# Identity products during the first tile loads, a halved last output tile, and a rearranged scaling of w_out

### What does this kernel compute?

```python
h = rmsnorm(x, norm_g)
proj = h @ w_in       # q, k, v, z_a, lr_f, lr_b, b_gate, c_gate, h_c, z_c
# A: gated linear attention, 4 heads (dk 128, dv 256), both directions
o = gla(q, k, v, g_f) + flip(gla_strict(flip(q), flip(k), flip(v), flip(g_b)))
o = o * rsqrt(mean(o * o, -1) + EPS) * gla_norm_g
y_a = o * silu(z_a)
# B: gated convolution of width 3 over 1024 channels
u = c_gate * h_c
y_c = b_gate * (conv3(u) + conv_b) * silu(z_c)
x = x + concat(y_a, y_c) @ w_out
out = rmsnorm(x, final_g)
```

### Which lines change?

Three places are changed. TensorE runs 48, 20, 24, 24 and 16 products of the identity with itself, into a bank that is not yet used, ahead of tiles 0 to 4. The last output tile is squared and summed by halves, the first while the second is not there yet, then multiplied by halves, and stored in two halves from two queues. Chunks 0 to 3 of w_out are scaled in slots 19, 22, 25 and 28 of head 2, and chunks 4 to 7 in rounds 1 to 4 of head 3; the store of a chunk and the load of the next one are issued a slot after the scaling, and the first chunk's load two slots ahead of it. The second load of scaled rows moves from round 4 to round 5 of head 3.

```diff
--- before.py
+++ after.py
@@ -20,7 +20,7 @@
 CONV_OFF = (OH, OC, OZC, OB)
 NCOL = 50
 CONV_BANK = (2, 3, 0, 1)
-SCALE_AT = (17, 19, 21, 23, 25, 27, 29)
+SCALE_AT = (19, 22, 25, 28)
 
 
 def build(S=4096):
@@ -238,6 +238,7 @@
         s_tss, s_tln, s_trstd = sem("tile_sumsq_done"), sem("tile_ln_done"), sem("tile_rstd_done")
         s_fin = sem("final_done")
         s_out = [sem("out_stored%d" % i) for i in range(3)]
+        s_left = sem("last_left_half_stored")
 
         def full(key):
             bank, no = fill_no[key]
@@ -298,8 +299,17 @@
                                        start=(k < 4), stop=(k >= 4))
                     ins.then_inc(full_s[b], 1)
 
+                def warm(n):
+
+                    for i in range(n):
+                        e.matmul(ps[:, 7, 0:128], lhsT=ident[:], rhs=ident[:], start=True, stop=True)
+
                 e.wait_ge(s_cst, 2)
                 for t in range(NT):
+                    if t < 4:
+                        warm((48, 20, 24, 24)[t])
+                    elif t == 4:
+                        warm(16)
                     if t >= 4:
                         if t % 4 == 0:
                             lowrank(t // 4 - 1)
@@ -676,8 +686,8 @@
                         decays(r)
                         vz_evac("vz_hi", r)
                         score_copy("A1", r - 1)
-                        if r == (NH - 1) * NG + 1:
-                            scale_w_out(7)
+                        if h == NH - 1 and r - r0 <= 4:
+                            scale_w_out(3 + r - r0)
                     r = r0 + NG - 1
                     v_evac("vz_lo", r)
                     score_copy("A0", r)
@@ -713,8 +723,22 @@
                     if n % 2 == 0 and n >= 4:
                         tile_rstd((n - 4) // 2)
                     out_rstd(hb + n)
-                for t in range(NT // 2 - 2, NT):
+                for t in range(NT // 2 - 2, NT - 1):
                     tile_rstd(t)
+
+                t = NT - 1
+                ss, lnv, rstd = tile_cols(t)
+                part = tile_cols(t - 1)[0]
+                e.wait_ge(*free(("out", 2 * t)))
+                e.activation(out=junk_r[:, 0:512], in_=r4[t % 3][:, 0:512], func=AF.Square, accum_out=part).then_inc(s_tss, 1)
+                e.wait_ge(s_tss, NT)
+                e.activation(out=part, in_=part, func=AF.Copy, bias=EPS, scale=1.0 / D).then_inc(s_tss, 1)
+                e.wait_ge(*free(("out", 2 * t + 1)))
+                e.activation(out=junk_r[:, 512:D], in_=r4[t % 3][:, 512:D], func=AF.Square, accum_out=ss).then_inc(s_tss, 1)
+                e.wait_ge(s_tss, NT + 2)
+                e.activation(out=lnv, in_=ss, func=AF.Ln, bias=part, scale=1.0 / D).then_inc(s_tln, 1)
+                e.wait_ge(s_tln, NT)
+                e.activation(out=rstd, in_=lnv, func=AF.Exp, scale=-0.5).then_inc(s_trstd, 1)
 
             @block.vector
             def _(e):
@@ -990,7 +1014,12 @@
                         y_evac(16 * NH - 1)
                     if i % 2 == 0:
                         final(i // 2 - 1)
-                final(NT - 1)
+                e.wait_ge(s_trstd, NT)
+                r = r4[(NT - 1) % 3]
+                for half in range(2):
+                    hs = slice(half * 512, (half + 1) * 512)
+                    e.scalar_tensor_tensor(out=r[:, hs], in0=r[:, hs], scalar=tile_cols(NT - 1)[2], in1=fg[:, hs],
+                                           op0=ALU.mult, op1=ALU.mult).then_inc(s_fin, 1)
 
             @block.gpsimd
             def _(e):
@@ -1154,10 +1183,14 @@
                         fwd_cast(NH - 1, n)
                     if n % 2 == 0 and n >= 6:
                         store_out((n - 6) // 2)
-                for t in range(NT // 2 - 3, NT):
+                for t in range(NT // 2 - 3, NT - 1):
                     store_out(t)
+                t = NT - 1
+                e.wait_ge(s_fin, NT + 1)
+                e.dma_start(out=out_d[t * 128:(t + 1) * 128, 512:D], in_=r4[t % 3][:, 512:D]).then_inc(s_out[t % 3], 16)
                 for i in range(3):
                     e.wait_ge(s_out[i], 16 * ((NT - i + 2) // 3))
+                e.wait_ge(s_left, 16)
 
             @block.sync
             def _(e):
@@ -1241,7 +1274,7 @@
 
                     e.wait_ge(*full(("vz_lo", (NH - 1) * NG + 2 + j)))
                     for i in range(2):
-                        e.wait_ge(s_wost[i], 64)
+                        e.wait_ge(s_wost[i], 32 * (j + 1))
                     e.dma_start(out=wo[:, wo_at(4 * j):wo_at(4 * j) + 4, :], in_=wos_d[:, 4 * j:4 * j + 4, :]).then_inc(s_wol[j], 16)
 
                 def load_yt(g):
@@ -1270,13 +1303,15 @@
                         transpose_y(h * NT - 2)
                         transpose_y(h * NT - 1)
                     for r in range(r0, r0 + NG - 2):
+                        if h == NH - 1 and 1 <= r - r0 <= 4:
+                            keep_w_out(3 + r - r0)
+                            if r - r0 < 4:
+                                stage_w_out(4 + r - r0)
                         store_t2(r)
                         if h and r == r0:
                             store_y(h * NG - 1)
-                        if h == NH - 1 and r == r0 + 1:
-                            keep_w_out(7)
-                        if h == NH - 1 and r - r0 in (3, 4):
-                            load_wo(r - r0 - 3)
+                        if h == NH - 1 and r - r0 in (3, 5):
+                            load_wo((r - r0 - 3) // 2)
                     if h < NH - 1:
                         for n in range(NT):
                             if 0 < n < NT - 1:
@@ -1288,13 +1323,12 @@
                             if n % 4 == 2 and n >= 6:
                                 store_y(h * NG + (n - 6) // 4)
                             if h == NH - 2:
-                                if n == SCALE_AT[0] - 1:
+                                if n == SCALE_AT[0] - 2:
                                     stage_w_out(0)
-                                if n in SCALE_AT:
-                                    c = SCALE_AT.index(n)
+                                if n - 1 in SCALE_AT:
+                                    c = SCALE_AT.index(n - 1)
                                     keep_w_out(c)
-                                    if c + 1 < 8:
-                                        stage_w_out(c + 1)
+                                    stage_w_out(c + 1)
                         for p in range(first_part(h, NT - 1), first_part(h, NT)):
                             store_after(p)
 
@@ -1311,6 +1345,9 @@
                         load_x4(n // 2 + 1)
                     if n % 8 == 2 and n // 8 + 1 < NG and n >= 10:
                         load_yt(n // 8 + 1)
+                t = NT - 1
+                e.wait_ge(s_fin, NT)
+                e.dma_start(out=out_d[t * 128:(t + 1) * 128, 0:512], in_=r4[t % 3][:, 0:512]).then_inc(s_left, 16)
     return nc
 
 
```

### What does the profiler show before the change?

How to read it: one execution, slowest core, us unless ns; L and a number is a source line. 1 busy time by engine, 2 the same in 40 slices (tenths; PEclk the granted TensorE clock), 3 DMA queues, 4 the chain that set the end, 5 groups by cost and what they waited for, 6 DMA issues and landing times.

```text
span 1190.0 us, 23214 instructions; the slowest of 8 cores (1183.7 to 1190.0 us)
## 1 busy us (share of the span) xinstructions
PE 1145.9 (96%) x6192; PEld 561.8 (47%) x6192; DVE 772.4 (65%) x1257; ACT 694.3 (58%) x1551; POOL 448.3 (38%) x687
## 2 busy tenths in 40 slices
PE   4899999999999999999999999999899999999995
PEld 2454444445544444554544445544344555554442
DVE  3588777766766767667677676755767655554333
ACT  5788667765555777555567765556777534442221
POOL 3133243236555232565543336544333422320000
PEclk9899999999999999999999999999999999999998
DMA  8667233106353100383511007546374647767762
GB/s 187 175 165 170 53 70 69 45 19 105 83 112 81 67 37 36 41 137 95 115 50 63 37 19 110 109 135 175 105 115 122 185 142 234 213 216 225 252 202 86
DMA packets 95727, 138.59 MB, mean 116 GB/s; under 512 B 36592, under 2 KB 69616, under 8 KB 95344
## 3 DMA queue, kind: packets, MB, share of 16 engines
q1 hardware_dynamic: 80320, 103.35, 30.5%
q0 software_dynamic: 15280, 33.76, 15.7%
HBM read 101.61 MB, written 46.14 MB: 124 GB/s over the span
## 4 chain that ended last, share of the span: by engine, by line
PE 84%; DMA 5%; DVE 3%; ACT 2%; issue 2%; SPq 2%; POOL 1%; DVEq 0%; ACTq 0%; POOLq 0%
PE ps L284 29%; PE ps L356 19%; PE ps L409 17%; PE ps L395 5%; PE ps L389 4%; DMA xt<-x 2%; DMA r<-w_out 2%; PE ps L442 1%; SPq L1219 1%; PE ps L333 1%; PE ps L328 1%; PE ps L496 1%; PE ps L312 1%; PE ps L331 1%; DMA wc<-w_cv 1%
## 5 line engine op out<-in xcount | busy, mean ns | idle before, releaser
L284 PE MATMUL ps<-hT,wc 128*128 128x512 bf16 x2048 | 468.6, 382 | 2.4 <-DMA wc<-w_cv 2.4
L284 PEld LDWEIGHTS ps<-hT,wc 128*128 128x128 bf16 x2048 | 199.0, 98 | 221.5 <-issue 11.9
L409 PE MATMUL ps<-whd,hT 128*128 128x512 bf16 x1024 | 230.8, 379 | 0.8 <-DVE t2r L833 0.8
L356 PE MATMUL ps<-wo,yt 128*128 128x512 bf16 x896 | 204.3, 379 | 0.0
L1099 POOL TENSOR_SCALAR sf<-T,Dall 128x256 bf16<-128x256 f32 x124 | 114.0, 919 | 173.7 <-DVE T L879 160.1
L409 PEld LDWEIGHTS ps<-whd,hT 128*128 128x128 bf16 x1024 | 99.0, 98 | 117.8 <-issue 9.1
L1091 POOL TENSOR_SCALAR sbs<-T,Dall 128x256 bf16<-128x256 f32 x124 | 113.0, 922 | 76.1 <-DVE T L860 74.5
L1063 POOL TENSOR_TENSOR yc<-t,sgz 128x512 bf16<-128x512 f32 x64 | 86.7, 1355 | 140.0 <-DVE t L750 140.0
L356 PEld LDWEIGHTS ps<-wo,yt 128*128 128x128 bf16 x896 | 87.6, 98 | 98.1
L545 ACT ACTIVATE junk_o<-ps 128x256 bf16<-128x256 f32 x128 | 48.7, 380 | 108.4 <-PE ps L333 100.7
L734 DVE TENSOR_TENSOR sgz<-ps,sgz 128x512 f32<-128x512 f32 x64 | 44.3, 692 | 102.1 <-ACT sgz L567 100.4
(11 more groups left out here) (103 smaller groups left out, 1776.1 us busy)
## 6 DMA issues: line engine op xcount, KB each, us to landing
xt<-x SPq DMA_DIRECT2D x32, 512.0 KB, 7.1
x<-x SPq DMA_DIRECT2D x32, 512.0 KB, 7.0
out<-r POOLq DMA_DIRECT2D x32, 512.0 KB, 5.4
t_scratch<-t2r SPq DMA_DIRECT2D x24, 512.0 KB, 2.8
t2r<-t_scratch SPq DMA_DIRECT2D x24, 512.0 KB, 4.8
wc<-w_cv POOLq DMA_DIRECT2D x32, 256.0 KB, 6.6
yT_scratch<-yc SPq DMA_DIRECT2D x64, 128.0 KB, 2.5
yt<-yT_scratch SPq DMA_DIRECT2D x16, 512.0 KB, 8.5
```

The lines of the kernel that those rows point to most:

```text
L284: ins = e.matmul(ps[:, b, :], lhsT=wc[c % 2][:, part, k, :], rhs=hT[:, g, k, :], start=(k == 0), stop=(k == KC - 1))
L356: ins = e.matmul(ps[:, b, :], lhsT=lhsT, rhs=wo[:, wo_at(c), half * 512:(half + 1) * 512], start=(c == 8), stop=(c == 7))
L409: ins = e.matmul(ps[:, b + j, :], lhsT=hT[:, group_of(r), k, tt * 128:(tt + 1) * 128], rhs=whd[:, k, 256:768], start=(k == 0), stop=(k == ...
```

### How fast was the old version?

| | |
|---|---|
| time, median of 3 runs (us) | 1191.56 |
| lowest and highest run (us) | 1190.01 and 1347.94 |
| the profiled execution's own time (us) | 1191.59 |
| span of its slowest core (us) | 1190.0 |
| spans of the 8 cores (us) | 1183.7 to 1190.0 |
| TensorE products busy, share of the span | 1145.9 us, 96% |
| VectorE busy | 772.4 us, 65% |
| ScalarE busy | 694.3 us, 58% |
| GpSimd busy | 448.3 us, 38% |

### What was expected?

TensorE was taken to bound the kernel almost everywhere, so only its waits could be won. The sum 5.8 - 1 + 1.5 + 0.2, or 6.5 us off 1191, gave 1184.5 us, range 1180.5 to 1188.5.

### What happened to the run time?

About level: a run takes 0.23% less time than it did.

The changed kernel takes 1188.53 us in the median of 22 runs, the kernel before 1192.12 us in 22 runs beside it. The ratio is 0.9977, with a 95% interval from 0.9971 to 0.9984: faster by 2.7 us (1.9 to 3.5). The forecast was 1184.5 us (1180.5 to 1188.5), a gain of 6.5 us. A few executions of either kernel ran with the clock of some cores held down and took 7 to 18% longer; the ratio and its interval leave them out, so that they differ a little from the quotient of the medians.

The account below looks back on a forecast made before the run.

Parts of the forecast that it names:

- the rearranged scaling: Scaling of w_out in head 2: four scalings three slots apart, load issued earlier; a gain of about 5.8 us.
- the scalings moved into head 3: Three scalings of w_out moved into the rounds of head 3, a whole round for each load; charged 1 us.
- the last tile: End of the kernel: half square saves about 0.5 us, halved store on two queues perhaps 1; 1.5 us together.
- the identity products: Start: may raise the clock of the first projections, but TensorE then waits for convolution weights; 0 to 0.5 us, 0.2 summed.
- TensorE bounds the kernel, and the scaling of w_out is the largest place where it waits: Whole kernel: the change can win only where TensorE waits, in three places, the scaling of w_out being the largest.
- The loss before, put at 8.3 us: Value products, head 2 to head 3 against head 1 to head 2: 232.47 against 224.15 us, 8.3 us more.
- What remains is 2.5 us, since the queue runs a slot late: Scalings left in head 2: some waits of 1 to 2 us stay, and 2.5 us of the loss remains.
- The way to a slower kernel, a late reload of scaled rows and delayed rounds: First output products wait for yT, ScalarE's work delays rounds: 12 us would give 1196 us; slower by over 2%: 0.02.

### Why was the prediction wrong: only about half of the scaling's loss went?

The forecast's sum was 5.8 us for the rearranged scaling, less 1 for the scalings moved into head 3, 1.5 for the last tile and 0.2 for the identity products. The step that failed is its largest term: the scaling brought 2.9 us in its slots, not 5.8.

The main cause of the measured gain is that ScalarE waits less for staged chunks of w_out in head 2 (9.7 us instead of 17.3 on the mean of the eight cores), and the main cause of its small size is that it still waits. The slots of head 2 (from the first scan of its last round to the first scan of head 3) take 147.8 us before and 144.9 us after on the mean of the cores, where the same stretch of head 1, without scalings, takes 141.5 us. With every scaling kept and the loads of the later chunks in these slots left out, they take 141.6 us after the change, and 142.6 us before it (the first load issued two slots earlier there). So the loads made 5.2 of the 6.3 us lost before, and 3.3 of the 3.4 us lost after; of the 2.9 us won, 1.9 are less waiting and 1.0 are the three scalings that moved away. After the change it is the waits and not the traffic of the loads: with the scalings four slots apart and all loads kept, four of the eight cores took 141.6 us. For the kernel before no run tells the two apart.

- **"TensorE bounds the kernel, and the scaling of w_out is the largest place where it waits": right.** The rearranged scaling alone made the kernel 2.1 us faster (0.9982 of before), of 2.7 us for the whole change.
- **The loss before, put at 8.3 us: wrong in size.** It was read from the slowest core of one execution, which lost 8.5 us by the scans (150.0 less 141.5); the eight cores lost 5.0 to 8.5, on the mean 6.3. The slowest core of an execution is the one on which most went wrong, and a change does not get back from all executions what it had lost in this one.
- **"What remains is 2.5 us, since the queue runs a slot late": right in kind, too small.** It is 3.4 us. The prediction expected waits of 1 to 2 us; they were up to 5.5 us. A scaling, the head norm behind it, the transposes of ytok (the normed attention output) in the queue, the issue of the store, and the next chunk's load form one loop; on the slowest core the scalings follow each other by 14.6, 10.9 and 13.6 us, where three slots take about 11.7 (3.89 us each). Before the last scaling ScalarE stood idle for 5.2 us and TensorE then for 2.88 us, and the eight products behind that took 1.2 us longer at a granted clock of 0.50, the lower of its two levels (1.2 of 2.4 GHz): 4.1 us, by which this core's slots were longer than with the later loads left out. With the scalings four slots apart the loop fits: 142.2 us in the slots, and 0.9949 of before, more than twice the gain. The last scaling stands in slot 28 in both, so that it is the spacing and not the place of the last one.
- **The charge of 1 us for the three scalings moved into the rounds of head 3: wrong, it was nothing.** The rounds take 12.31 us, one of them 12.6, with one scaling in them and with four. By luck this error made the miss smaller.
- **The last tile, put at 1.5 us: half of that.** From the last residual to the end the eight cores take 10.70 us instead of 11.47. The scale is ready 0.34 us earlier (1.60 us after the residual for 1.94), the product in two halves costs 0.13 us more, and the last store lands 2.3 us after its issue instead of 2.9, with 256 KB instead of 512. The prediction took the 7.6 us from the last issue to the end for the store; but 4.8 us of them come after its landing, most of them a drain of GpSimd (4.1 us), and stayed as they were. The Trainium skill, "DMA: Bandwidth & Descriptors", section "Anatomy of one DMA — SWDGE (gpsimd) path", says that a DMA has a fixed part beside one in proportion to its bytes; by its fit (2.0 us and 436 GB/s) half of the 512 KB would be an estimated 0.6 us less, and the trace agrees with 2.9 less 2.3.
- **The identity products, put at 0 to 0.5 us: right as far as the runs can tell.** Without them the kernel is at 0.9974 of before (0.9964 to 0.9984), with them at 0.9977 (0.9971 to 0.9984). The first eight transposes take 0.61 us with them and 1.01 before, but TensorE then waits 3.50 us for tile 4, and 1.30 us for the weights of the second convolution block.
- **The way to a slower kernel, a late reload of scaled rows and delayed rounds: did not come.** The rounds of head 3 are as they were.

By the cores' means the slots gave 2.9 us, the end 0.8, and the start 0.3, which is within its scatter (the first stage ends at 139.2 to 144.4 us between the cores before); the mean span fell by 3.9 us. The timed gain, 2.7 us (1.9 to 3.5), is that of the slowest cores, and the profiled execution after was a little better than the others (mean span 1183.5 us, where twenty timed ones have 1184.0 on the mean).

What stays open is why a wait of up to about 4 us cost nothing in slot 16 and one of 3 us did in slot 26. The scalings put two slots earlier (17, 20, 23 and 26) left the slots at 145.5 us, so that it is not the short last slots behind the scaling alone; on one of its cores the trace shows that ScalarE had caught up by then, and the forward states behind VectorE and GpSimd had not. The stall that followed there was 2.37 to 2.39 us on seven of the eight cores, for last waits of 3.2 to 5.7 us, and the kernel before has a stall of 2.39 us for such a state, about eight microseconds before the slots end, on seven cores too. So what a wait costs comes in part as a step. No run separated the number of waits from their place.

### What carries over to other kernels?

Work that is put into slots of another loop with a load behind it needs its whole loop within the spacing: not only the load, but all that stands between one use and the issue of the next load, here a norm, two transposes and a store on one queue. To find what waits cost, leave the loads out and keep the work: that showed here in one run that four scalings cost 0.1 us and the loads 3.3; a run that keeps the loads and gives them more room (here four slots) then tells the waits from the traffic. Read a loss from all cores before it goes into a sum: here the slowest core showed 8.5 us and the mean was 6.3.

### What was not expected of the hardware?

- The load of one 512 KB chunk took 4.57 to 7.64 us within one stretch of one core, and from scaling to scaling it took 10.9 to 14.6 us there, where the spacing of three slots gives 11.7.
- Three microseconds of ScalarE's waits were absorbed or not by where they stood: first waits of 3.4 to 3.7 us in slot 16 left the slots at 141.6 us, and a last wait of 3.2 us in slot 26 (two cores with the scalings two slots earlier) left them at 143.6.
- A stall of TensorE can cost more than its length: after 2.88 us idle the granted clock was 0.50 from 833.7 to 836.6 us, and eight products took 3.08 us instead of 1.89. After the change this came on five of the eight cores, and on none with the later loads left out or with the scalings four slots apart. The Trainium skill, "TensorE: Matmul & The Clock Gate", section "What's actually happening", says that the clock has two levels, 1.2 and 2.4 GHz, by how busy TensorE was; the granted 0.50 and 1.00 agree with it.
- From the landing of the last store to the end of the span it takes 4.8 us on every core of both kernels, 4.1 of them a drain of GpSimd on the slowest core, so that the stretch from the last issue to the end says little about the store.
